# A hybrid decoder block on eight cores: the pooling map folded into the output projection's weights

## The edit

`pool_w` is stored transposed and loaded as float32 at the start, by SyncE's queue rather than GpSimd's. VectorE multiplies it by the channel scale once. In iteration 2 eight matmuls multiply the scaled map by the lower half of `w_out`, and ScalarE and VectorE copy the products back over that half. `poolproj` and `pscale` are gone; `wout` reads the pooled values themselves for its k = 4 to 7, now first in each group. They lie in a ring of three buffers.

```diff
-            def poolproj(b):
-                if b == 0:
-                    e.wait_ge(*d_pw.at(0))
+            def fold_pool():
+                e.wait_ge(*d_wout.at(0))
+                e.wait_ge(*pwd.at(0))
                 for g in range(4):
-                    e.wait_ge(*pled.at((b, g)))
-                    bk = bank(("pp", b, g), psc, (b, g))
-                    mms(bk[:], [(poolw[:, g, :], plT[b % 2][:, g, :])]).then_inc(*m_pp.ev((b, g)))
+                    for hf in range(2):
+                        bk = bank(("pw", g, hf), pwed if hf else pwe, g)
+                        mms(bk[:], [(poolw[:, g, :], w_out[:, 4 + g, hf * 512:(hf + 1) * 512])]).then_inc(*m_pw.ev((g, hf)))
...
                     if b == 0:
-                        e.wait_ge(*d_wout.at(0))
-                    e.wait_ge(*psc.at((b, 3)))
-                    e.wait_ge(*d_y.at(b))
+                        e.wait_ge(*pwe.at(3))
+                        e.wait_ge(*pwed.at(3))
+                    e.wait_ge(*pled.at((b, 3)))
                 i, hf = g // 2, g % 2
                 bk = bank(("wout", b, g), xw, (b, g))
-                mms(bk[:], [(yT[:, i, k * 128:(k + 1) * 128] if k < 4 else yT[:, k, i * 128:(i + 1) * 128], w_out[:, k, hf * 512:(hf + 1) * 512])
-                            for k in range(KD)]).then_inc(*m_wout.ev((b, g)))
+                for k in range(4, 8):
+                    e.matmul(bk[:], lhsT=plT[b % 3][:, k - 4, i * 128:(i + 1) * 128], rhs=w_out[:, k, hf * 512:(hf + 1) * 512], start=(k == 4), stop=False)
+                if g == 0:
+                    e.wait_ge(*d_y.at(b))
+                for k in range(4):
+                    ins = e.matmul(bk[:], lhsT=yT[:, i, k * 128:(k + 1) * 128], rhs=w_out[:, k, hf * 512:(hf + 1) * 512], start=False, stop=(k == 3))
+                ins.then_inc(*m_wout.ev((b, g)))
...
                 stage1(it)
+                if it == 2:
+                    fold_pool()
                 if it >= 1:
                     conv(it - 1)
...
-                if it >= 1:
-                    poolproj(it - 1)
...
-            def pscale(b):
-                if b:
-                    e.wait_ge(*m_wout.at((b - 1, 7)))
+            def fold_pool():
                 for g in range(4):
-                    e.wait_ge(*m_pp.at((b, g)))
-                    e.activation(out=yT[:, 4 + g, :], in_=PB["pp", b, g][:], func=AF.Copy, scale=vcol(V_PSC + g)).then_inc(*psc.ev((b, g)))
+                    e.wait_ge(*m_pw.at((g, 0)))
+                    e.copy(out=w_out[:, 4 + g, 0:512], in_=PB["pw", g, 0][:]).then_inc(*pwe.ev(g))
...
+                if it == 0:
+                    e.wait_ge(*d_pw.at(0))
+                    for g in range(4):
+                        ins = e.tensor_scalar(out=poolw[:, g, :], in0=pwf[:, g, :], scalar1=vcol(V_PSC + g), scalar2=None, op0=ALU.mult)
+                    ins.then_inc(*pwd.ev(0))
+                if it == 2:
+                    for g in range(4):
+                        e.wait_ge(*m_pw.at((g, 1)))
+                        e.tensor_copy(w_out[:, 4 + g, 512:1024], PB["pw", g, 1][:]).then_inc(*pwed.ev(g))
...
-                    if b >= 2:
-                        e.wait_ge(*m_pp.at((b - 2, g)))
-                    e.tensor_tensor(out=plT[b % 2][:, g, :].rearrange("p (a m) -> p a m", a=4), in0=z[:, :, 4:132], in1=u[:, :, 4:132],
+                    if b == 1:
+                        e.wait_ge(*pwd.at(0))
+                    if b >= 3:
+                        e.wait_ge(*m_wout.at((b - 3, 7)))
+                    e.tensor_tensor(out=plT[b % 3][:, g, :].rearrange("p (a m) -> p a m", a=4), in0=z[:, :, 4:132], in1=u[:, :, 4:132],
...
-            e.dma_start(out=poolw[:], in_=dpoolw).then_inc(*d_pw.ev(0, 16))
...
+            e.dma_start(out=pwf[:], in_=dpoolw).then_inc(*d_pw.ev(0, 16))
```

More of the change, by code:

```diff
@@ L119, in emit_program @@
         gffnb = alloc([128, D], F32, [cur[0]])
+        pwf = alloc([128, 4, 128], F32, [cur[0]])
         pl1 = alloc([128, 4, BT], BF16, cur)
@@ L147, in emit_program @@
         hsq = alloc([128, 16, 128], F32, o)
-        yT = alloc([128, 8, BT], BF16, o)
+        yT = alloc([128, 4, BT], BF16, o)
+        pl2 = alloc([128, 4, BT], BF16, o)
         ysl = alloc([128, 16, 128], BF16, o)
-        plT = [alloc([128, 4, BT], BF16, o), pl1]
+        plT = [alloc([128, 4, BT], BF16, o), pl1, pl2]
         o = [E0]
@@ L213, in emit_program @@
         m_conv, hc_, hsq_, lred, m_stat, lsm = sig("m_conv"), sig("hc"), sig("hsq"), sig("lred"), sig("m_stat"), sig("lsm")
-        lap, lap2, yln, m_pp, psc, m_wout, xw = sig("lap"), sig("lap2"), sig("yln"), sig("m_pp"), sig("psc"), sig("m_wout"), sig("xw")
+        lap, lap2, yln, pwd, m_pw, pwe, pwed, m_wout, xw = sig("lap"), sig("lap2"), sig("yln"), sig("pwd"), sig("m_pw"), sig("pwe"), sig("pwed"), sig("m_wout"), sig("xw")
         m_k, kte, m_a, ate, m_vt, vte, m_vw, vwe = [sig(n) for n in ("m_k", "kte", "m_a", "ate", "m_vt", "vte", "m_vw", "vwe")]
@@ L447, in tensor @@
                 wout(NB - 2, g)
-            poolproj(NB - 1)
             fold_q()
@@ L620, in scalar @@
                     conv_sq(it - 1, 1)
-                if it >= 1:
-                    pscale(it - 1)
             normed("mem", 0, xin[:, 0, :])
@@ L636, in scalar @@
             silu(NB - 1, 1)
-            pscale(NB - 1)
             e.wait_ge(*dgx.at(0))
+            e.wait_ge(*pled.at((NB - 1, 3)))
             for h in range(4):
@@ L1218, in sync @@
                 load_att(u)
-            e.wait_ge(*m_pp.at((NB - 1, 3)))
             e.dma_start(out=gffnb[:], in_=dgffn).then_inc(*d_gffn.ev(0, 16))
@@ L1319, in _prep_inputs @@
         "w_in": f(w_in[:, [4, 0, 5, 1, 6, 2, 7, 3, 8, 9, 10, 11]]),
-        "pool_w": f(np.asarray(inputs["pool_w"][0], np.float32).transpose(1, 0, 2)),
+        "pool_w": f(np.asarray(inputs["pool_w"][0], np.float32).transpose(2, 0, 1)),
         "w_out": rows128(inputs["w_out"][0]),
```

## The program it belongs to

```python
h = rmsnorm(x, norm_mix_g); u = h @ w_in                     # 2048 x 1024 -> 1536, per sequence
y_conv = silu(layernorm(causal_conv31(val * sigmoid(gate)))) # 512 channels
pooled = [trailing_mean(u_g, w) - u_g for w in (2, 4, 8, 16)] # 4 groups of 128 channels
y_pool = einsum("bsgc,gcd->bsgd", pooled, pool_w) * pool_scale
x = x + concat(y_conv, y_pool) @ w_out                       # 1024 -> 1024
x = x + cross_attention(rmsnorm(x), rmsnorm(mem))            # 4 heads, 256 memory tokens
x = x + (silu(gate(u2)) * val(u2)) @ w_down                  # u2: conv3 of rmsnorm(x) @ w_up, 2 x 2816
return rmsnorm(x)
```

## Where the time went without the edit

| | |
|---|---|
| measured time | median 1732.9 us of 3 runs (1729.35 to 1743.11) |
| profiled execution, slowest core | span 1721.8 us (cores: 1690.0 to 1721.8) |
| TensorE matmul busy | 1606.7 us, 93% |
| VectorE | 1196.9 us, 70% |
| ScalarE | 834.2 us, 48% |
| GpSimd | 549.7 us, 32% |
| chain that ended last | TensorE 69%, DMA 14%, VectorE 7% |

### Its profile

One profiled execution on the slowest core, in us unless ns is written; L12 is line 12 of the kernel. 1 busy time (PEld: TensorE's weight loads), 2 busy tenths in 40 slices (PEclk: granted clock), 3 DMA queues, 4 the chain that ended last, 5 costly groups with the idle time before them and its releaser, 6 DMA issues.

```text
span 1721.8 us, 30307 instructions; the slowest of 8 cores (1690.0 to 1721.8 us)
## 1 busy us (share of the span) xinstructions
PE 1606.7 (93%) x8528; PEld 769.7 (45%) x8528; DVE 1196.9 (70%) x2349; ACT 834.2 (48%) x1695; POOL 549.7 (32%) x804
## 2 busy tenths in 40 slices
PE   3679999999798999999999999999999999999997
PEld 1345544556343444444444444444444444444433
DVE  3465667676745767677977787778786877787754
ACT  2443555442446657666564454444544545544431
POOL 4666435556000000001433333333233333333320
PEclk9889999999899999999999999999999999999999
DMA  8558666768655889977554745655647456554411
GB/s 181 114 112 185 160 165 190 194 192 209 117 163 166 196 188 205 203 198 252 168 176 112 215 140 154 182 159 156 188 144 206 144 155 191 150 163 130 139 67 74
DMA packets 148197, 284.36 MB, mean 165 GB/s; under 512 B 79456, under 2 KB 89824, under 8 KB 147168
## 3 DMA queue, kind: packets, MB, share of 16 engines
q1 hardware_dynamic: 132288, 215.70, 42.3%
q0 software_dynamic: 5952, 31.07, 11.4%
q10 hardware_dynamic: 9792, 35.66, 6.9%
HBM read 239.77 MB, written 59.77 MB: 174 GB/s over the span
## 4 chain that ended last, share of the span: by engine, by line
PE 69%; DMA 14%; DVE 7%; issue 5%; ACT 3%; ACTq 1%; SPq 0%; DVEq 0%; POOLq 0%; POOL 0%
PE pmb L280 67%; DMA t<-x 8%; DMA x<-t 5%; DVE t L841 2%; PE pmb L327 1%; ACT t L493 1%; ACTq L581 1%; ACT t L527 1%; DVE t L702 1%; DVE t L700 0%; DVE t L803 0%; PE ptb L288 0%; DVE t L798 0%; DVE t L704 0%; PE ptb L399 0%
## 5 line engine op out<-in xcount | busy, mean ns | idle before, releaser
L280 PE MATMUL pmb<-t,t 128*128 128x512 bf16 x6816 | 1509.1, 383 | 41.7 <-DVE t L803 7.4
L280 PEld LDWEIGHTS pmb<-t,t 128*128 128x128 bf16 x6816 | 668.2, 99 | 854.0 <-issue 83.8
L841 DVE SCALAR_TENSOR_TENSOR t<-pmb,t,t 128x511 f32<-128x511 f32 x352 | 262.1, 745 | 102.6 <-POOL t L1046 81.3
L559 ACT ACTIVATE t<-pmb,t 128x512 f32<-128x512 f32 x352 | 274.8, 784 | 76.4 <-PE pmb L280 76.0
L1054 POOL TENSOR_TENSOR t<-t 128x512 bf16<-128x512 f32 x176 | 231.4, 1315 | 196.3 <-ACT t L565 145.7
L844 DVE SCALAR_TENSOR_TENSOR t<-pmb,t,t 128x510 f32<-128x510 f32 x352 | 263.5, 749 | 36.7
L482 ACT ACTIVATE t<-t 128x1024 bf16<-128x1024 f32 x132 | 139.4, 1056 | 228.3 <-DVE t L803 172.7
L1046 POOL TENSOR_TENSOR t<-t,t 128x2 f32<-128x2 f32 x264 | 68.4, 259 | 440.1 <-ACT t L559 381.6
L803 DVE TENSOR_TENSOR t<-pmb,t 128x512 f32<-128x512 f32 x192 | 128.5, 686 | 99.7 <-PE pmb L280 82.7
L565 ACT ACTIVATE t<-t 128x512 f32<-128x512 f32 x176 | 110.5, 628 | 71.6 <-DVE t L844 71.4
L558 ACT COPY t<-pmb 128x2 f32<-128x2 f32 x264 | 41.4, 157 | 172.4 <-PE pmb L280 172.2
(11 more groups left out here) (84 smaller groups left out, 948.9 us busy)
## 6 DMA issues: line engine op xcount, KB each, us to landing
t<-wub SPq DMA_DIRECT2D x176, 512.0 KB, 4.2
t<-x SPq DMA_DIRECT2D x92, 512.0 KB, 5.6
t<-x ACTq DMA_DIRECT2D x64, 512.0 KB, 10.6
x<-t SPq DMA_DIRECT2D x60, 512.0 KB, 6.6
out<-t SPq DMA_DIRECT2D x32, 512.0 KB, 5.0
wub<-w_up POOLq DMA_DIRECT2D x22, 512.0 KB, 8.5
t<-w_down POOLq DMA_DIRECT2D x11, 512.0 KB, 8.3
t<-t SPq DMA_DIRECT2D x128, 34.0 KB, 7.6
```

The costliest lines, as they stand in the source:

```text
L280: ins = e.matmul(out, lhsT=l, rhs=r, start=(i == 0), stop=(i == n - 1))
L559: e.activation(out=aGV[n % NA][:, xi, :], in_=bk[:], func=AF.Identity, scale=vcol(V_FW + ch * 3 + 2), bias=vcol(V_FB + ch)).then_inc(*fa.e ...
L841: e.scalar_tensor_tensor(out=a[:, 1:512], in0=bk[:, 0:511], scalar=vcol(V_FW + ch * 3 + 1), in1=a[:, 1:512], op0=ALU.mult, op1=ALU.add).th ...
```

## Expected

The prediction took TensorE to bound the steady mixer iterations. Its terms, 4.3 + 9 + 2 - 3.7 = 11.6 us less, gave 1721 us, between 1711 and 1733 in 8 of 10 cases.

## On the chip

New time over old: 1.0057, so slower.

The changed kernel took 1745.6 us (median of 20 runs) against 1735.6 us for the kernel before (20 runs beside it). The ratio is 1.0057, with a 95% interval of 1.0035 to 1.0078: slower by about half a per cent. 1721 us had been forecast. The medians are of all runs; the ratio leaves out those in which the cores of one die ran longer at a lower clock.

A forecast was written before the change was run, and what follows sets the result against it.

The forecast's parts named there:

- the forecast gain of 15.3 us: Mixer: 4.3 us for removed matmuls, 9 us of bank waits and 2 us of other TensorE idle time, before the fold's cost.
- The term for the fold: Mixer, once: eight matmuls at 1.7 us, plus their copies and an earlier load at about 2 us, 3.7 us against the gain.
- TensorE is the bound: Steady mixer iterations: TensorE, busy 47.8 to 47.9 us of every 50, was claimed to set the pace.
- 4.3 us for the removed matmuls: Mixer: four matmuls fewer per block, 0.87 us each block, counted in about five of eight blocks where TensorE is the bound.
- The 9 us from the relaxed ring of banks: Iteration ends in the mixer: four groups leave the ring of PSUM banks, so 9 of 11.5 us of waits go.
- The two waits: Iteration ends, for PSUM banks: 7.4 us for VectorE's residual adds, 4.1 us for the statistics' read, over five iterations.
- The FFN was left as it was: Behind the mixer: the prediction claimed that attention and FFN are untouched.
- the two gains that the prediction named: Mixer: 4.3 us from removed pooling matmuls and 9 us from waits for banks that the relaxed ring ends.
- The way that the prediction named for a slower end: Mixer: shorter iterations crowd loads, rows land later, adds stay the bound, the fold delays iteration 2's outputs; near 1737 us.

## Review

### Why the prediction was wrong

**What made the kernel slower was the fold, where it stands in ScalarE's order.** The fold's copies are ScalarE's work behind four row loads, and issuing those took ScalarE 5.8 to 11.8 us. TensorE has six banks for eight products and waited for the first copy, 5.1 to 10.8 us on the eight cores, with the convolution behind it. From the first convolution to the second it took 52.4 us instead of 43.9 us, on a core whose clock was nearly the same in both (0.91 and 0.88). Added alone to the kernel before, the fold gave a ratio of 1.0048 [1.0015, 1.0082], and the whole change 1.0057. With the copies put ahead of the loads that interval was 46.6 us, the ratio 1.0027 [0.9987, 1.0066], and the mean span of all cores that of the kernel before within 0.1 us. That is the cause of the slowdown; why the forecast gain of 15.3 us did not stand against it is a second matter, below.

**The term for the fold was mis-sized.** The prediction took 1.7 us for its matmuls and 2 us for the copies and an earlier load. The matmuls are right. The copies were taken as about 2 us together with the earlier load, without what stands ahead of them in ScalarE's order. The interval from the first convolution to the second grew by 8.6 us: 1.7 us of matmuls, 6.1 us of wait on that core, and 0.8 us of the rest. The mean span of all cores grew by as much, 8.6 us, when the fold alone was added to the kernel before.

**The step that failed on the other side: "TensorE is the bound".** TensorE was busy 47.8 us of every 50, and from this followed 4.3 us for the removed matmuls. But a second path, from the statistics over the layer norm, the silu and the normalization to the next transposes, was longer still, by 0.2 us. On cores without a lowered clock the shortest iteration with transposes was 46.81 us with the pooling matmuls and 46.83 us without. With a layer norm shorter by six instructions it fell to 45.1 us without them and only to 46.6 us with them. So once that path is shorter, the removed work is worth 1.5 us of such an iteration (0.87 us of them are the matmuls, 0.28 us a wait for the statistics' bank); as long as it is not, nothing.

**The 9 us from the relaxed ring of banks did not come.** The prediction took the waits for banks as time that would be won. The two waits did go, 11.4 us to 1.1 us on one core, but others rose in their place and the sum went from 12.5 to 15.3 us. With the old order of banks restored, and no fold in either kernel, the ratio was 1.0031 against 1.0030. The chain had shown row loads of 25 us ahead of the adds. The same adds stand ahead of the layer norm in VectorE's order, so letting TensorE go first should leave the rest of the loop waiting for the same rows; this last step is argued, no run changed the loads. The forecast gains were 15.3 us in all. With the fold left out the mean span of all cores was 1716.2 us, against 1714.8 us for the kernel before: none of them showed.

**What was right.** The FFN was left as it was: 927.0 us before and 926.2 us after, in the mean over the cores. That the attention was too is not shown: from the eighth convolution to the FFN the mean went from 366.7 to 375.4 us, with cores up to 20 us apart. At the mixer's end, from the seventh to the eighth convolution, where no transposes follow, the interval fell from 23.64 to 22.34 us on every core. There the two gains that the prediction named did come, but only together: with the pooling matmuls gone and the old order of banks it stayed at 23.64 us, because TensorE then waited for the read of the statistics' bank, a wait that the pooling matmuls had filled. The way that the prediction named for a slower end had the fold delaying iteration 2 in it, at 1737 us, with the loads as its main reason. The fold gave most of it; that the loads landed later because iterations were shorter is not shown.

**What stays open.** Whether the kernel without the stall is still a little slower than the kernel before is not settled: 1.0027 with the fold's copies ahead of the row loads and 1.0030 without the fold, intervals that hold 1. The stretch from the eighth convolution to the FFN was longer in both (373.1 and 372.1 us against 366.7 us), for a reason that no run looked for. No run took out the smaller parts of the change, the map's load through SyncE's queue and the ring of three buffers. Nor was it tried what the iterations bound by row loads would take with faster loads.

### What to carry to other kernels

Before a small one-time step is put on an engine, read what stands ahead of it in that engine's order, DMA issues too, and count who holds banks meanwhile: a copy of 0.6 us held up TensorE by 5 to 11 us. An engine that is busy 95% of an iteration may still not be the bound: here a loop through other engines was longer by 0.2 us in the shortest iterations. Follow the loop once round from an iteration's matmul to the same one of the next before pricing removed work at its full time, and look for the wait of 0.3 us in the trace: it marks the path that holds the pace.

### What the hardware showed that was not expected

Issuing a row load was not always short: ScalarE's 32 issues in the changed kernel took 0.33 to 4.85 us each on core 0 (median 0.64 us), and four in a row 11.8 us. The Trainium skill, page "DMA: Bandwidth & Descriptors", section "Issuing engines are not separate DMA queues", says that the time to start a DMA on the issuing engine is usually small relative to the DMA itself. By the medians this trace agrees, 0.64 us for an issue against 16.3 us from issue to landing on that core. The longest issue, 4.85 us, and the four in a row, 11.8 us, were not small, and it is those that held TensorE up.

Cores 0 to 3 of the profiled changed kernel had a granted clock of 0.81, neither of TensorE's two levels, for some 140 us in all between 65 and 226 us. Eight matmuls took 2.10 us there and 1.73 us at full clock. The page "TensorE: Matmul & The Clock Gate" of the Trainium skill, section "Seeing it yourself", names such a third state, 13/16, a limit for a whole die. The value agrees with the trace; the reach did not always: in the kernel without the fold, from 175 to 200 us, two cores of die 0 had it and two did not. The windows of cores 1 and 2:

```profile
175.00:200.00 25.00, 20.90 (x128) 10.17 (x127) 17.41 (x39) 14.46 (x27) 6.24 (x8) 1.00 0.41 114
175.00:200.00 25.00, 25.00 (x121) 11.57 (x120) 15.62 (x33) 14.65 (x28) 6.37 (x8) 0.81 0.42 131
```
